# Halved first load and last stores, two small loads on ScalarE's queue, and item copies placed ahead of a weight split

### What is the reference?

```python
# first block
f1 = swiglu(rms_norm(x, ffn1_pre_g), w_gate, w_up, w_down)      # 1024 -> 2816 -> 1024
x = x + 0.5 * rms_norm(f1, ffn1_post_g)
m = token_mixer(rms_norm(x, mix_pre_g), w_in, ...)              # the first mixer
x = x + rms_norm(m, mix_post_g)
x = x + 0.5 * rms_norm(swiglu(rms_norm(x, ffn2_pre_g), ...), ffn2_post_g)

# token_mixer
fq, fk, fv, fgate, dq, dk, dv = split(h @ w_in)
fox_o = causal_attention(fq, fk, fv, cumsum(log_sigmoid(fgate + b)))      # 8 heads of 64
a1, a2 = causal_attention(q1, k1, v), causal_attention(q2, k2, v)         # 4 heads, rope on q, k
diff_o = rms_norm(a1 - lam * a2, subln_g) * (1 - lam_init)
return concat(fox_o, diff_o) @ w_out

# second block, twice
x = x + 0.5 * swiglu_ffn(x, ...)
x = x + hybrid_mixer(rms_norm(x), ...)
x = x + 0.5 * swiglu_ffn(x, ...)
```

### What was edited?

The 64 KB identity table and the small gain table are issued by ScalarE at the head of its program, no longer by SyncE. The first input tile is loaded in two halves with a semaphore each, and the first transposes wait for their half. In the first mixer ScalarE copies its differential items before the split `ahead(11)`, no longer after it; TensorE waits for the first two of the four items before the first scores, and for the others before the second scores. The output is stored in four half tiles in place of two whole ones, each as soon as its half of `x` is ready.

```diff
@@ -296,7 +296,10 @@
 
         def wait_x(eng, ph, t, h):
             if ph["index"] == 0:
-                eng.wait_ge(x_loaded[t], 16)
+                if t == 0:
+                    eng.wait_ge(sem("x_half_loaded"), 16)
+                if (t, h) != (0, 0):
+                    eng.wait_ge(x_loaded[t], 16)
             else:
                 eng.wait_ge(x_ready, ph["x0"] + 2 * t + h + 1)
 
@@ -1326,8 +1329,12 @@
             pe.wait_ge(att_pt_act, fox["n"])
             pe.wait_ge(att_pt_dve, fox["n"])
             pe_items(pe, st, diff_items, 4)
-            pe_items_left(pe, st)
+            first_two = st["item"] - 2
+            pe.wait_ge(item_act, (first_two + 1) // 2)
+            pe.wait_ge(item_dve, first_two // 2)
             for i in range(DH + 2):
+                if i == 1:
+                    pe_items_left(pe, st)
                 if i < DH:
                     dif_scores_of(pe, i)
                 if i < 2:
@@ -1396,8 +1403,8 @@
             act_attention(act, fox, beside)
             ahead(10)
             evac1(act, ph, 5, 0)
+            evac_items(act, st, diff_items, 0, 4)
             ahead(11)
-            evac_items(act, st, diff_items, 0, 4)
             for i in range(DH + 2):
                 if i < DH:
                     dif_exp_of(act, i)
@@ -2321,9 +2328,8 @@
         @block.sync
         def _(sp):
             first_unit = A["ffn_units"][0][0]
-            sp.dma_start(ident, A["const_table"][:, 0:P]).then_inc(ident_loaded, 16)
-            sp.dma_start(x[:, 0, :], A["x"][0, 0:P, :]).then_inc(x_loaded[0], 16)
-            sp.dma_start(gains[:, :, :], A["gains"]).then_inc(first_loaded, 16)
+            sp.dma_start(x[:, 0, half(0)], A["x"][0, 0:P, half(0)]).then_inc(sem("x_half_loaded"), 16)
+            sp.dma_start(x[:, 0, half(1)], A["x"][0, 0:P, half(1)]).then_inc(x_loaded[0], 16)
             sp.dma_start(raw[0][:, 0:UNIT // 2], first_unit[:, 0:UNIT // 2]).then_inc(edge_loaded, 16)
             sp.dma_start(x[:, 1, :], A["x"][0, P:2 * P, :]).then_inc(x_loaded[1], 16)
             sp.dma_start(raw[0][:, UNIT // 2:UNIT], first_unit[:, UNIT // 2:UNIT]).then_inc(raw_loaded[0], 16)
@@ -2335,9 +2341,10 @@
                 else:
                     sp_mix2(sp, ph)
             for t in range(NT):
-                sp.wait_ge(x_ready, n_x + 2 * t + 2)
-                sp.dma_start(out[0, t * P:(t + 1) * P, :], x[:, t, :]).then_inc(stored, 16)
-            sp.wait_ge(stored, 16 * NT)
+                for h in range(2):
+                    sp.wait_ge(x_ready, n_x + 2 * t + h + 1)
+                    sp.dma_start(out[0, t * P:(t + 1) * P, half(h)], x[:, t, half(h)]).then_inc(stored, 16)
+            sp.wait_ge(stored, 16 * 2 * NT)
 
         @block.gpsimd
         def _(pool):
@@ -2383,6 +2390,8 @@
 
         @block.scalar
         def _(act):
+            act.dma_start(ident, A["const_table"][:, 0:P]).then_inc(ident_loaded, 16)
+            act.dma_start(gains[:, :, :], A["gains"]).then_inc(first_loaded, 16)
             chain = Chain(act, sem("act_chain"))
             for prev, ph in zip([None] + info, info + [None]):
                 if prev is None:
```

### What did one profiled run look like?

The page is one execution under the profiler, slowest core; times in us unless marked ns, Lnnn a source line. Parts: engine busy times, 40 slices in busy tenths (PEclk is TensorE's granted clock), DMA queues, the critical chain, the costliest instruction groups (busy, mean ns, idle before and its releaser), DMA issues.

```text
span 1735.0 us, 22224 instructions
## 1 busy us (share of the span) xinstructions
PE 1718.3 (99%) x8444; PEld 1418.0 (82%) x8444; DVE 1019.4 (59%) x1415; ACT 839.0 (48%) x1091; POOL 107.7 (6%) x137
## 2 busy tenths in 40 slices
PE   8999999999999999999999999999999999999999
PEld 6888887788888888888888888888887888888887
DVE  5444755754556444768667445554447686674553
ACT  5344555643444344566554434443445665544342
POOL 2000200200003000110011000020001100110000
PEclk9999999999999999999999999999999999999999
DMA  7554542455457555534334554575555343345542
GB/s 280 191 206 178 177 162 90 151 201 194 172 191 228 191 202 177 179 122 146 122 122 170 191 197 171 192 227 192 198 176 183 121 147 122 122 170 186 202 169 97
DMA packets 69310, 299.85 MB, mean 173 GB/s; under 512 B 5328, under 2 KB 7568, under 8 KB 44016
## 3 DMA queue, kind: packets, MB, share of 16 engines
q1 hardware_dynamic: 66608, 291.62, 48.3%
q0 software_dynamic: 2624, 7.15, 1.6%
HBM read 297.71 MB, written 1.05 MB: 172 GB/s over the span
## 4 chain that ended last, share of the span: by engine, by line
PE 98%; DVE 1%; ACT 1%; DMA 0%; issue 0%; POOL 0%; SPq 0%; ACTq 0%
PE ps L543 13%; PE ps L541 13%; PE ps L542 13%; PE ps L605 9%; PE ps L607 9%; PE ps L606 9%; PE ps L813 6%; PE ps L815 6%; PE ps L814 5%; PE ps L562 2%; PE ps L563 2%; PE ps L589 2%; PE ps L903 1%; PE ps L349 1%; PE ps L569 1%; PE ps L565 1%
## 5 line engine op out<-in xcount | busy, mean ns | idle before, releaser
L259 DVE TENSOR_TENSOR w_lo<-raw,w_hi 128x2048 fp32r<-128x2048 f32 x275 | 624.7, 2290 | 215.0 <-ACT w_hi L252 214.6
L252 ACT ACTIVATE w_hi<-raw 128x2048 fp32r<-128x2048 f32 x275 | 520.3, 1913 | 57.9 <-PE ps L815 31.3
L541 PE MATMUL ps<-w_hi,aT_hi 128*128 128x512 f32 x960 | 379.4, 395 | 0.0
L543 PE MATMUL ps<-w_hi,aT_lo 128*128 128x512 f32 x960 | 374.6, 390 | 0.0
L542 PE MATMUL ps<-w_lo,aT_hi 128*128 128x512 f32 x960 | 373.9, 389 | 0.0
L699 ACT ACTIVATE tmp<-ps,stats 128x256 f32<-128x256 f32 x132 | 62.6, 474 | 579.0 <-PE ps L543 569.5
L742 DVE TENSOR_TENSOR tmp<-tmp,ps 128x256 f32<-128x256 f32 x132 | 55.7, 422 | 338.5 <-ACT tmp L699 338.4
L543 PEld LDWEIGHTS ps<-w_hi,aT_lo 128*128 128x128 f32 x960 | 180.1, 188 | 38.4
L542 PEld LDWEIGHTS ps<-w_lo,aT_hi 128*128 128x128 f32 x960 | 180.5, 188 | 36.0
L541 PEld LDWEIGHTS ps<-w_hi,aT_hi 128*128 128x128 f32 x960 | 180.3, 188 | 35.7
L605 PE MATMUL ps<-w_hi,act_hi 128*128 128x512 f32 x528 | 207.0, 392 | 0.0
(11 more groups left out here) (300 smaller groups left out, 1789.5 us busy)
## 6 DMA issues: line engine op xcount, KB each, us to landing
raw<-in_ffn_units SPq DMA_DIRECT2D x197, 1024.0 KB, 4.9
raw<-in_w_in SPq DMA_DIRECT2D x34, 1024.0 KB, 5.3
raw<-in_w_gate SPq DMA_DIRECT2D x24, 1024.0 KB, 5.2
raw<-in_w_out SPq DMA_DIRECT2D x12, 1024.0 KB, 4.9
qk_t<-in_nsa_cmp_w POOLq DMA_DIRECT2D x8, 512.0 KB, 5.6
raw<-in_w_br_b SPq DMA_DIRECT2D x4, 1024.0 KB, 4.9
raw<-in_w_br_a SPq DMA_DIRECT2D x2, 1024.0 KB, 4.9
raw<-in_w_br_c SPq DMA_DIRECT2D x2, 1024.0 KB, 4.9
```

The lines of the kernel that those rows point to most:

```text
L252: nc.scalar.activation(w_hi[w][:, :], raw[k][:, :], ACT.Copy).then_inc(hi_ready, 1)
L259: nc.vector.tensor_tensor(w_lo[w][:, :], raw[k][:, :], w_hi[w][:, :].bitcast(F32), ALU.subtract)\
L541: nc.tensor.matmul(dst, aT_hi[:, a, toks], hi[:, k, :], start=a == 0, stop=False)
L543: last = nc.tensor.matmul(dst, aT_lo[:, a, toks], hi[:, k, :], start=False, stop=a == KC - 1)
```

### How long did it take before?

| | before |
|---|---|
| median of three runs | 1736.12 us |
| the profiled execution's own time | 1737.12 us |
| its span | 1735.0 us |
| granted TensorE clock | 1.00 throughout |
| PE busy | 1718.3 us (99%) |
| DVE busy | 1019.4 us (59%) |
| ACT busy | 839.0 us (48%) |
| share of PE in the chain that ended last | 98% |
| input tile load, 512 KB, issue to landing | 3.9 us the first, 5.7 us the second |
| ident load, 64 KB, issue to landing | 2.0 us |
| first half of the first weight unit, 512 KB | issued at 2.12 us, 4.9 us to landing |
| ACT table load at the start | 0.73 us, takes 1.28 us |
| last store issued | 1731.96 us |

### What did the forecast say?

PE, busy in 99% of the span, was taken as the limit, so gains should reach the end. Start 1.0, mixer 1.8 and end 0.6 sum to 3.4 us off 1736.1, giving 1732.7 us, range 1731.3 to 1734.5.

### Did it help?

New time over old: 0.9977, so close to no change.

The kernel after takes 1732.8 us (median of 14 runs, 1732.24 to 1733.51) against 1736.33 us before in the same session (14 runs, 1735.85 to 1738.38). The ratio is 0.9977, with a 95% interval of 0.997 to 0.9984: 0.23% less time, 3.5 us by the medians and 2.8 to 5.2 us by the interval. The ratio itself stands for 4.0 us: five of the 14 runs before lay at 1738.27 to 1738.38 us, while none after lay above 1733.51.

A forecast was written before the change was run, and what follows sets the result against it.

The forecast's parts named there:

- The mixer: First mixer: copies first and scores waiting for two of four items remove the whole 1.80 us wait; gain 1.8 us.
- The prediction's aside: First mixer: the softmax exponentials start about 1.6 us earlier although the weight split then comes before them.
- The start: Kernel start: first half input tile about 1.1 us earlier, bringing the first weight matmul at 10.88 us forward by 1.0 us.
- The earlier slot: Kernel start: small loads on ScalarE's queue let the first half tile be issued one slot (0.46 us) earlier.
- The end: Last output store: 512 KB moves in about 1.4 us; its last half alone needs about 0.6 us less.
- The strongest way to a slower kernel: Start: ScalarE's loads follow its 1.28 us table load, start loses 2 us, later boundaries wait; about 1737.5 us; slower given 0.05.

### Why the prediction came true, and which of its steps did not

The cause of the 3.5 us (ratio 0.9977, 0.997 to 0.9984) is three waits that TensorE or the end of the kernel no longer has, none of which is given back on the way to the end: 1.80 us before the first differential scores, 0.92 us before the first weight matmul, 0.67 us in the last store, 3.4 us together. The forecast was 1732.7 us from 1.8 + 1.0 + 0.6; 1732.8 us was measured. That the terms of the mixer and of the store came out is not luck. The size of the start's term is partly, as another load released the first transposes, and that the medians agree within 0.1 us is luck, as the median of the unchanged kernel alone was 1736.33 us in this comparison and 1737.47 and 1737.51 us in the two later ones.

**The mixer, 1.8 us forecast, 1.80 measured.** It was read as a wait of 1.80 us of TensorE for ScalarE's last item copy, which stood behind a 1.90 us weight split. In the trace after, the scores follow the transposes with no idle time. With this part alone the kernel took 1734.68 us (ratio 0.9984, 0.9975 to 0.9993), and from the scores to the end it took 1448.00 us against 1448.03 before. The prediction named both edits and their joint effect rightly. What it did not say is how they share the gain: with ScalarE's order changed and the scores still waiting for all four items, TensorE waited 0.87 us, now for VectorE's copy of the last item, so the order gives 0.93 us and the relaxed wait on top of it 0.87. An engine that is named as the releaser hides the next one; here it was done 1.0 us earlier. The prediction's aside that the exponentials start 1.6 us earlier was too high: counted from the item transposes, the first one starts 3.81 us after them in place of 5.02, 1.2 us earlier, since the weight split now stands ahead of it. TensorE waited for no exponential in either trace.

**The start, 1.0 us forecast, 0.92 measured at the first weight matmul.** The size was right and the account of it only in part. The prediction said that the first half tile comes about 1.1 us earlier, as it is issued one slot of the queue earlier and carries half the bytes. It did land at 4.0 us in place of 5.1, but the first transposes, 0.95 us earlier, were released by the identity table, which landed later still. The earlier slot by itself was worth nothing to that landing: with only the two small loads moved to ScalarE's queue, the whole tile was issued 0.46 us earlier, took 4.4 us in place of 3.9 and landed at 5.1 us as before. The identity table beside it held the first transposes until 5.39 us (5.20 before), the gain table held VectorE until 6.76 us (6.39 before), and the first weight matmul came at 11.10 us, against 10.88. With only the tile halved the first transposes started at 3.96 us, but the second tile was issued a slot later, its transposes, which stand ahead of the first weight matmul, started at 9.73 us (8.35 to 9.31 in the four profiles with the start of before), and the first weight matmul came at 11.35 us. So neither part alone brings the first weight matmul forward. Together they give 9.96 us in one profile and 9.92 us in another: the identity table then lands at about 4.2 us, and the second tile, issued at 2.12 us in place of 2.59, starts its transposes at 7.70 and 7.86 us. None of this is given back: from the second group of four matmuls on `aT_lo`, at 16 us, to the end the kernel with the start's part alone took 1716.87 us, against 1716.91 before. So the halves answer for the first landing and the freed slots for the second tile. On a second issuing queue the Trainium skill (DMA: Bandwidth & Descriptors, "Issuing engines are not separate DMA queues") says that loads started by different engines still run on the same 16 DMA engines, and that only the issuing time is saved. The traces agree: a slot on SyncE's queue is 0.46 us, and the 64 KB load issued beside a 512 KB tile took 4.6 us in place of 2.0.

**The end, 0.6 us forecast, 0.67 measured.** The last 256 KB land 2.0 us after the issue, 512 KB took 2.6 us. With the stores alone changed the stretch from the last residual add to the end was 0.57 us shorter (3.24 us against 3.81).

**The strongest way to a slower kernel** was that ScalarE would issue its loads only behind its table load, and that small packets among large ones would cost the start 2 us. The first half did not happen: the loads are issued at 0.73 and 1.18 us and the table load follows at 1.66. The second half was real but small: with the small loads alone moved, both of them landed late (4.6 and 5.6 us after their issue in place of 2.0 and 3.6), and there it cost 0.2 us at the first weight matmul.

**Left out: the clock.** The prediction took the pace of the first matmuls as given. In four profiles of kernels with the same start, the first 20 matmuls on weights take 6.00, 6.05, 6.21 and 7.21 us, mainly by where their spacing changes from 0.43 to 0.23 us. Of the 3.9 us between the two profiled spans 0.30 us is that and not the change. The timed runs of one kernel spread over 3.3 us (1735.67 to 1739.01 over all sets of before), and the mean granted clock of the single runs points to the same cause: of 52 runs of the unchanged kernel, the 25 up to 1737.20 us all have 1.000, and 21 of the 27 from 1737.47 us on have 0.999. A profile in which the clock was seen to fall to 0.50 for nearly 7 us, that with the small loads alone moved, has 0.998 and the longest of the profiled times, 1738.82 us. So the slower runs are probably those in which the clock fell again after the start; no run of the unchanged kernel with 0.999 has a trace, so this is argued and not shown, and one run of the kernel with the mixer's part alone has 0.999 at 1734.03 us, among its fastest. Why the 14 runs of the kernel after lie within 1.3 us, while the one with the same start and nothing else has 3 of 11 runs some 1.8 us above the rest, stays open and was not tried; the kernel with the mixer's part alone has no such group either, though its start is the unchanged one.

From the second group of four matmuls on `aT_lo`, at 16 to 20 us, to the end, the kernel with the whole change takes 1714.23 us, 0.4 us less than the parts alone add up to (1716.91 less 1.63 and 0.65, 1714.63 us). About 0.3 of it lies between that group and the mixer, where the kernel with the mixer's part alone took 0.20 us more than before (265.37 against 265.17 us), that with the stores alone 0.06 us more, and that with the whole change 0.05 us less (265.12 us); why is not shown.

### What carries over to other kernels?

Where one engine is busy for 99% of the span, count its waits and take each away at the place where it stands; here such gains of one or two microseconds arrived whole at the end. Before an order is changed so that one releaser comes earlier, look for the one that ends just behind it, and relax the wait to what is really read. A load cut in two takes a slot in its queue, so pay for that slot with another queue in the same change, and judge the start by the first real matmul and not by the first landing.

### What was not expected of the hardware?

- The matmuls' pace at the start is not a property of the kernel. With the same start, the spacing of 512-column matmuls went from 0.43 to 0.23 us somewhere between 12 and 16 us, which is worth up to 1.2 us; the profile's granted clock reads 1.00 over the whole of it in seven of the eight traces. In the eighth, with the small loads alone moved, a spacing of 0.43 us stands beside a granted clock of 0.50 (1.2 GHz) and one of 0.23 us beside 1.00 (2.4 GHz). The Trainium skill (TensorE: Matmul & The Clock Gate, Part 1) says that the array starts at 1.2 GHz and that one kernel shows different numbers of slow matmuls from run to run; the spacings agree, with about three slow ones on weights in one trace and about ten in another from the same start, while the recorded clock does not show it.
- The clock can also fall again. In the profile with the small loads alone moved the pace was 0.23 us from the first weight matmul on, PE was then idle for 1.07 of 2 us, the granted clock fell to 0.50 in that wait and stayed there until about 19.5 us although PE was busy without a pause from 13.34 us on; this was the longest of the profiled runs, 1738.82 us.
- A 64 KB load issued at 0.73 us, at the same time as a 512 KB one from another engine's queue, released its reader at 5.39 us; issued beside a 256 KB one it released it at 4.25 us; issued at 0.73 us but alone ahead of the tile on one queue, it landed 2.0 us after its issue.
